# The MLP down projection of a hybrid decoder layer by one level of Strassen, and the second norm's transpose by DMA

## What was changed

Down is split into 2 x 2 blocks per half: 8 prompt tiles make two blocks of 4 tiles of rows, the contraction of 4096 makes two blocks of 2048, the output of 1024 columns two blocks of 512. Instead of eight block products (512 matmuls a half) seven are made (448), of sums and differences of the blocks. The products are added into f32 arrays in SBUF (`crow`), the sums of activation blocks are made on DVE (`asum`), and the sums of weight blocks are made once, in 16 units spread over earlier stages (`unit`), and kept in DRAM (`wd_d`), from which both halves load all seven weight operands. The sample tile is computed with four of these weight operands, again 64 matmuls. The rows of a tile are complete only after the last or the last but one product; `finish` then norms, adds and stores one tile after another, with two buffers `XL` for the residual; tile 15 is now the last. The weight buffers are laid out by a new allocator. The second norm's output is scaled with its gain on DVE, where ACT wrote it before, and is turned by one DMA transpose a tile in place of the eight TensorE transposes and the DVE copy.

```diff
+    def dma_t(self, q, out, in_, semkey, name="xpose"):
+        cnt = self.dma_cnt.get(semkey, 0) + 16
+        self.dma_cnt[semkey] = cnt
+        return self.add(q, lambda e: e.dma_start_transpose(out=out, in_=in_), reads=[in_], writes=[out],
+                        name=name, dma=(semkey, cnt))
...
+    w_dn = din("w_dn", [16, 128, 4, 512])
...
+    wd_d = nc.dram_tensor("wd_d", [7, 128, 16, 512], BF16, kind="Internal").ap()
...
-        MY = [arv(o + i * 4096, F32, [D]) for i in range(2)]
-        XL = [arv(o + 8192 + i * 4096, F32, [D]) for i in range(2)]
-        JUNK_D = arv(o + 16384, BF16, [D])
+        G2R = arv(o + 26624, F32, [D])
+        GPO = arv(O_G, F32, [D])
+        XL = [arv(o + i * 4096, F32, [D]) for i in range(2)]
+        JUNK_D = arv(o + 8192, BF16, [D])
...
-            P.act(HN[i % 2], x1, AF.Identity, scale=ss, name="hn")
+            P.stt("dve", HN[i % 2], x1, ss, G2R, ALU.mult, ALU.mult, name="hn")
+            P.dma_t("sp", htile(i), HN[i % 2], "tr%d" % (i % 2))
             if i + 3 < NT:
                 load_xr(i + 3)
-
-        def s_tr(i):
-            to_hT(HN[i % 2], i, C_G2)
...
-                    post += [lambda j=j: s_tr(j - 1)] if j else []
...
-                loads[("dn", half, b)] = dict(n=4)
+                loads[("up", half, b)] = dict(n=8192, lead=24 if half else 16)
...
-        def down_out(i, b2):
-            P.act(JUNK_D, pm, AF.Square, accum_out=ss, name="sq_mlp")
-            rstd_from(ss)
-            my = MY[i % 2]
-            P.stt("dve", my, pm, ss, GPO, ALU.mult, ALU.mult, name="mlpn")
-            touch(b2 + 1)
-            P.tt("pool", my, my, XL[i % 2], ALU.add, name="y")
-            P.dma("sp", ydst(i), my, "y%d" % (i % 2), name="ystore", is_output=True)
-
-        def load_xl(i):
-            P.dma("sp", XL[i % 2], x1_d[i, :, :], "xl%d" % (i % 2), name="x1load", deps=[x1_store[i]])
...
+        PRODS = [(3, "A11", 3), (4, "A22", 2), (1, "S1", 5), (2, "S2", 0), (5, "S5", 1), (7, "A12", 4), (6, "A21", 6)]
+        ADDS = {3: [(0, 1, "="), (1, 1, "=")], 4: [(0, 0, "="), (1, 0, "=")], 1: [(0, 0, "+"), (1, 1, "+")],
+                2: [(1, 0, "+"), (1, 1, "-")], 5: [(0, 1, "+"), (0, 0, "-")], 7: [(0, 0, "+")], 6: [(1, 1, "+")]}
+        SAMPLE = {3: ("x1", 1, "="), 4: ("x2", 0, "="), 2: ("xs", 0, "+"), 5: ("xs", 1, "+")}
+        HIGH = AR_BYTES
+        O_S1, O_S2, O_C1 = HIGH - 16384, HIGH - 32768, HIGH - 49152
+        BIG = {"S1": O_S1, "S5": O_S1, "S2": O_S2}
+        O_C = [[0, O_C1], [0, 16384]]
+        O_CS, O_XS = O_C1, O_C1 + 4096
...
+        def evict(dst, b, how):
+            src = PS[:, b, :]
+            if how == "=":
+                P.copy("act", dst, src, name="c0")
+            elif how == "+":
+                P.tt("dve", dst, src, dst, ALU.add, name="c+")
+            else:
+                P.tt("dve", dst, dst, src, ALU.subtract, name="c-")
+
+        def load_xl(i):
+            k = xl_at[i] = rot("xl", 2)
+            P.dma("sp", XL[k], x1_d[i, :, :], "xl%d" % k, name="x1load", deps=[x1_store[i]])
+
+        def crow(half, i):
+            l = i - HBASE[half] // 128
+            if l == 8:
+                return arv(O_CS, F32, [D])
+            return arv(O_C[half][l // 4], F32, [4, D])[:, l % 4, :]
+
+        def down_out(half, i):
+            c = crow(half, i)
+            ss = stat()
+            P.act(JUNK_D, c, AF.Square, accum_out=ss, name="sq_mlp")
+            rstd_from(ss)
+            P.stt("dve", c, c, ss, GPO, ALU.mult, ALU.mult, name="mlpn")
+            P.tt("pool", c, c, XL[xl_at[i]], ALU.add, name="y")
+            P.dma("sp", ydst(i), c, "y%d" % i, name="ystore", is_output=True)
+
+        def tail_out(half, i, b, s0):
+            c = crow(half, i)
+            lo, hi = c[:, 0:512], c[:, 512:1024]
+            s1 = stat()
+            P.tt("dve", hi, PS[:, b, :], hi, ALU.add, name="c+")
+            P.act(JUNK_D[:, 512:1024], hi, AF.Square, accum_out=s1, name="sq_l1")
+            P.act(s1, s1, AF.Sqrt, bias=s0, scale=1.0 / D, name="sqrt_l")
+            P.tt("dve", hi, hi, GPO[:, 512:1024], ALU.mult, name="gp1")
+            P.add("dve", lambda e: e.reciprocal(s1, s1), reads=[s1], writes=[s1], name="rstd")
+            xl = XL[xl_at[i]]
+            for hh, (v, q) in enumerate(((lo, "sp"), (hi, "act"))):
+                P.stt("dve", v, v, s1, xl[:, hh * 512:(hh + 1) * 512], ALU.mult, ALU.add, name="yl")
+                P.dma(q, ydst(i)[:, hh * 512:(hh + 1) * 512], v, "yl%d" % hh, name="ystore", is_output=True)
...
+        pend, st7, done_ctr, xl_at = [], {}, [0, 0], {}
+
+        def finish(half, order):
+            k = done_ctr[half]
+            done_ctr[half] += 1
+            down_out(half, order[k])
+            if k + 2 < len(order):
+                load_xl(order[k + 2])
...
-            for G in groups:
...
+                if half == 0 and f == 31:
+                    n_u0 = len(steps)
+                if half == 1 and f == 31:
+                    n_u1 = len(steps)
+            A = [[actT[:, k * 16:(k + 1) * 16, i * 512:(i + 1) * 512] for k in range(2)] for i in range(2)]
+            sv = lambda nm: arv(BIG[nm], BF16, [16, 512])
+            pre = {}
+
+            def asum(nm, x, y, op, q, half=half, A=A, sv=sv):
+                dst = sv(nm) if nm[0] == "S" else A[int(nm[1]) - 1][int(nm[2]) - 1]
+                r = slice(4 * q, 4 * q + 4)
+                P.tt("dve", dst[:, r, :], x[:, r, :], y[:, r, :], op, name="as" + nm)
+
+            SUMS = {3: ("S1", A[0][0], A[1][1], ALU.add), 4: ("S2", A[1][0], A[1][1], ALU.add),
+                    2: ("S5", A[0][0], A[0][1], ALU.add), 5: ("A12", A[0][1], A[1][1], ALU.subtract),
+                    7: ("A21", A[1][0], A[0][0], ALU.subtract)}
+            for pi, (p, an, bi) in enumerate(PRODS):
+                st = {}
+                tile_major = half == 1 and p in (6, 7)
+                for q in range(4):
+                    w = [("dn", half, p, qq) for qq in range(4)
+                         if tile_major or qq == q or (half == 1 and q == 0 and p in SAMPLE)]
+
+                    def fn(half=half, p=p, an=an, q=q, st=st, tile_major=tile_major, A=A, actT=actT, t0=t0,
+                           asum=asum, SUMS=SUMS, sv=sv):
+                        if p == 3 and q == 0 and half == 0:
+                            P.dma("sp", GPO, bcast(g_post_mlp), "gpo")
+                        wd = lambda c: arv(W.off[("dn", half, p, c // 4)], BF16, [4, 512])[:, c % 4, :]
+                        aop = sv(an) if an[0] == "S" else A[int(an[1]) - 1][int(an[2]) - 1]
+                        if q == 0 and half == 1 and p in SAMPLE:
+                            xn, nh, how = SAMPLE[p]
+                            xa = [actT[:, k * 16:(k + 1) * 16, 1024:1152] for k in range(2)]
+                            xs = arv(O_XS, BF16, [16, 128])
+                            src = {"x1": xa[0], "x2": xa[1], "xs": xs}[xn]
+                            b = bank()
+                            for c in range(16):
+                                P.mm(PS[:, b, :], src[:, c, :], wd(c), start=(c == 0), stop=(c == 15))
+                            evict(crow(1, 16)[:, nh * 512:(nh + 1) * 512], b, how)
+                            touch(b)
+                            if p == 4:
+                                P.tt("dve", xs, xa[0], xa[1], ALU.add, name="asXS")
+                        if tile_major:
+                            b = bank()
+                            for c in range(16):
+                                P.mm(PS[:, b, :], aop[:, c, q * 128:(q + 1) * 128], wd(c), start=(c == 0), stop=(c == 15))
+                            done = [(q, b)]
+                        else:
+                            if q == 0:
+                                st["b"] = [bank() for _ in range(4)]
+                            for c in range(4 * q, 4 * q + 4):
+                                for t in range(4):
+                                    P.mm(PS[:, st["b"][t], :], aop[:, c, t * 128:(t + 1) * 128], wd(c),
+                                         start=(c == 0), stop=(c == 15), signal=(c == 15 or (c % 4 == 3 and t == 3)))
+                            done = list(enumerate(st["b"])) if q == 3 else []
+                        if p in SUMS:
+                            nm, x, y, op = SUMS[p]
+                            asum(nm, x, y, op, q)
+                        base = HBASE[half] // 128
+                        for t, b in done:
+                            if half == 1 and p == 6 and t == 3:
+                                st["last"] = b
+                                continue
+                            for i, nh, how in ADDS[p]:
+                                evict(crow(half, base + 4 * i + t)[:, nh * 512:(nh + 1) * 512], b, how)
+                            touch(b)
+                        order = ([16] if half else []) + list(range(base, base + 8))
+                        if p == 7 and q == 0:
+                            for i in order[:2]:
```

(100 more changed lines are left out.)

92 lines of the change are left out of this document (46 added, 46 removed).

## What the kernel has to compute

```python
def rmsnorm(x, g):
    xf = x.astype(jnp.float32)
    r = lax.rsqrt(jnp.mean(xf * xf, axis=-1, keepdims=True) + EPS)
    return (xf * r * g.astype(jnp.float32)).astype(x.dtype)

def layer(x, ...):                      # D_MODEL 1024, D_FF 4096
    h = rmsnorm(x, g_pre_mix)
    p = h @ w_in                        # six column blocks of 1024
    ...                                 # gated causal convolution, multiscale pooling, gates
    x = x + rmsnorm(merged @ w_o, g_post_mix)
    h2 = rmsnorm(x, g_pre_mlp)
    f = jnp.square(jax.nn.relu(h2 @ w_up)) @ w_down
    x = x + rmsnorm(f, g_post_mlp)
```

## The kernel as it stood

| what | value |
|---|---|
| median time of 3 runs | 1002.69 us |
| the profiled execution, slowest core | span 1002.3 us |
| spans of the 8 cores | 999.5 to 1002.3 us |
| TensorE (PE) busy | 984.1 us, 98% |
| DVE, ACT, POOL busy | 478.5, 331.0, 87.4 us |
| share of PE in the chain that ended last | 93% |
| DMA moved | 114.48 MB |
| granted clock of each die | 0.995, 0.994 of 2.4 GHz |

### One profiled run, no edit

One profiled execution on the slowest core, in us unless ns is written; L12 is line 12 of the kernel. 1 busy time (PEld: TensorE's weight loads), 2 busy tenths in 40 slices (PEclk: granted clock), 3 DMA queues, 4 the chain that ended last, 5 costly groups with the idle time before them and its releaser, 6 DMA issues.

```text
span 1002.3 us, 15565 instructions; the slowest of 8 cores (999.5 to 1002.3 us)
## 1 busy us (share of the span) xinstructions
PE 984.1 (98%) x5470; PEld 486.3 (49%) x5470; DVE 478.5 (48%) x808; ACT 331.0 (33%) x664; POOL 87.4 (9%) x114
## 2 busy tenths in 40 slices
PE   7799999999999999999999999999999999999997
PEld 5554444444455445454544444444445555544443
DVE  3578756764667676777364546101114444301012
ACT  3444322223544453333355455101113333301011
POOL 2300000000000000000000001002131000002021
PEclk8899999999999999999999999999999999999999
DMA  8999954343444651325444647903189964312032
GB/s 180 219 250 171 195 116 85 63 79 72 113 110 102 148 117 32 64 45 127 88 128 107 145 107 138 198 21 126 51 176 194 184 112 85 55 31 97 30 127 84
DMA packets 26860, 114.48 MB, mean 114 GB/s; under 512 B 3360, under 2 KB 3616, under 8 KB 22432
## 3 DMA queue, kind: packets, MB, share of 16 engines
q0 software_dynamic: 13104, 65.54, 38.6%
q1 hardware_dynamic: 13392, 47.65, 14.1%
q10 hardware_dynamic: 288, 0.30, 0.1%
HBM read 160.01 MB, written 19.01 MB: 179 GB/s over the span
## 4 chain that ended last, share of the span: by engine, by line
PE 93%; DMA 2%; DVE 2%; issue 1%; ACT 1%; POOL 0%; DVEq 0%; ACTq 0%; SPq 0%; POOLq 0%
PE PS L138 92%; DMA AR<-x_p 1%; PE PS L142 1%; DMA AR<-w_a 1%; DVE AR L168 1%; ACT AR L155 1%; DVE AR L158 1%; POOL AR L129 0%; ACT STAT L155 0%; DVE AR L163 0%; DVE STAT L501 0%; DVEq L223 0%; DVE STAT L403 0%; ACTq L223 0%; DVE STAT L938 0%
## 5 line engine op out<-in xcount | busy, mean ns | idle before, releaser
L138 PE MATMUL PS<-AR 128*128 128x512 bf16 (+1 forms) x5096 | 956.4, 349 | 0.7 <-DVE AR L158 0.7
L138 PEld LDWEIGHTS PS<-AR 128*128 128x128 bf16 x5096 | 459.8, 99 | 479.1 <-issue 2.0
L155 ACT ACTIVATE AR<-PS 128x512 f32<-128x512 f32 (+3 forms) x222 | 130.0, 588 | 411.2 <-PE PS L138 384.6
L158 DVE TENSOR_TENSOR AR<-AR 128x512 bf16<-128x512 f32 (+7 forms) x264 | 169.2, 652 | 75.1 <-ACT AR L155 60.2
L158 DVE TENSOR_TENSOR AR<-PS,AR 128x512 f32<-128x512 f32 (+1 forms) x122 | 73.6, 611 | 88.4 <-PE PS L138 56.7
L403 DVE RECIPROCAL STAT<-STAT 128x1 f32<-128x1 f32 x50 | 8.0, 161 | 224.1 <-ACT STAT L155 223.6
L155 ACT ACTIVATE AR<-PS,CS 128x512 f32<-128x512 f32 (+1 forms) x80 | 48.9, 621 | 77.2 <-PE PS L138 66.5
L168 DVE SCALAR_TENSOR_TENSOR AR<-AR,CS 128x512 f32<-128x512 f32 (+1 forms) x80 | 53.7, 671 | 31.5 <-ACT AR L155 14.5
L158 DVE TENSOR_TENSOR AR<-WPG 128x512 bf16<-128x512 f32 x53 | 37.7, 711 | 52.9 <-ACT WPG L155 52.7
L158 POOL TENSOR_TENSOR AR<-AR 128x1024 f32<-128x1024 f32 x16 | 37.7, 2371 | 181.4 <-DVE AR L168 129.0
L155 ACT ACTIVATE AR<-AR,CS 128x512 f32<-128x512 f32 (+1 forms) x40 | 26.3, 658 | 82.1 <-DVE AR L158 66.1
(11 more groups left out here) (41 smaller groups left out, 147.8 us busy)
## 6 DMA issues: line engine op xcount, KB each, us to landing
AR<-x_p SPq DMA_DIRECT2D x32, 512.0 KB, 9.0
AR<-w_up POOLq DMA_DIRECT2D x16, 1024.0 KB, 11.4
AR<-w_down POOLq DMA_DIRECT2D x16, 1024.0 KB, 10.9
AR<-w_m POOLq DMA_DIRECT2D x16, 768.0 KB, 9.6
x_d<-AR SPq DMA_DIRECT2D x17, 512.0 KB, 5.5
AR<-x_d SPq DMA_DIRECT2D x17, 512.0 KB, 5.1
y_p<-AR SPq DMA_DIRECT2D x16, 512.0 KB, 3.9
AR<-w_a POOLq DMA_DIRECT2D x24, 256.0 KB, 13.9
```

Of the source, the lines that this page charges most:

```text
L138: return self.add("pe", lambda e: e.matmul(out, lhsT, rhs, start=start, stop=stop), reads=[lhsT, rhs], writes=[out], signal=sig, name="mm")
L155: return self.add("act", lambda e: e.activation(out, in_, func, **kw), reads=rd, writes=wr, name=name)
L158: return self.add(eng, lambda e: e.tensor_tensor(out, in0, in1, op), reads=[in0, in1], writes=[out], name=name)
```

## Forecast, written ahead of the run

The prediction took TensorE to bound the kernel, busy without a gap in the down stage. Its sum was 1002.7 - 36 + 2 (stalls) + 17 (end), written as 985; it predicted 984 us, range 972 to 993.

## Timing with the edit

Faster: a run takes 0.65% less time than it did.

The changed kernel took 996.04 us (median of 13 runs), the kernel before 1002.69 us. The ratio is 0.9935, with a 95% interval of 0.9914 to 0.9957: faster by 0.65%, about 6.6 us.

A forecast was written before the change was run, and what follows sets the result against it.

The forecast's parts named there:

- What leaves TensorE: Down stage and second norm: 128 matmuls fewer (27.4 us), transposes gone (7.7 us), some 1 us of waits; 36 us off.
- Stalls on TensorE: New DVE sums and DMA traffic lie mostly beside TensorE, DMA share 0.25 in the down stage; 2 us of stalls allowed.
- The end: Behind the last matmul: tiles 9 to 15 pass two residual buffers, 7.9 us a pair; about 23 us against 6, 17 back.
- The transposes by DMA: Second norm: TensorE transposes go, eight taking 0.45 us, 17 tiles giving 7.7 us, plus some 1 us of waits before them.

## Afterwards

### Why the prediction was wrong

The direction (a little faster) was right, the size was not: 984 us was forecast, 972 to 993 as the range, and 996.0 was measured. The main cause: about 37 us leave TensorE and 19 us come back behind the last matmul, where 36 and 17 had been forecast; but another 10.6 us come back because making the weight sums lets weights come late on the slowest core, and for this 2 us had been allowed. (The forecast's own sum, 1002.7 - 36 + 2 + 17, is 985.7; it was written as 985, and 984 was given.)

**What leaves TensorE, forecast at 36 us: right.** The forecast was 128 matmuls of 214 ns (27.4 us), 136 transposes (7.7 us) and 1 us of waits. With 12 of the 16 weight-sum units left out, so that nothing was late, the last matmul ended at a median of 958.3 us, against 995.1 us before: 36.8 us. The three best cores of the changed kernel itself end it at 957.9 to 958.4.

**Stalls on TensorE, allowed at 2 us: the step that failed.** The forecast argued that the new work lies beside TensorE, because DVE is half idle and the DMA share in the down stage is 0.25. In the down stage that was right, TensorE has no gap there. But the weight sums are not made in the down stage. They are made in the mixer and up stages, and there the DMA share was already 0.41 and 0.61 before; it went to 0.77 and 0.79. The 0.61 stood right above the 0.25 in the forecast's own rows, the 0.41 in the same trace: a share of the stage where the loads are used was taken for the one where they are made. On the slowest core of the profiled execution TensorE waited 7.2 us for late weights and 1.0 us for a norm, waits that the kernel before did not have, and behind the longest wait, 4.8 us, the granted clock was 0.50 for 3 us and 0.79 for 5 us. With 12 of the 16 units left out the time fell from 996.0 to 985.5 us, no core waited for weights after the first 31 us, and the spread of the cores fell from 11.5 to 3.5 us. That shows the cause, and its price, about 10.6 us. Making the same units earlier gave 1002.8 us: the waits moved from `w_up` to `w_m`. How much of it is the bytes, how much the sums on DVE and how much the order, in which a store, a load and a store follow each other through one buffer and two queues, is not told apart by this. The DMA transposes have a part in where it strikes: with them alone, and with them and four units, no core waited for `w_up` or `w_m` (with them alone, one core waited 2.5 us for a down weight); with all units and the transposes on TensorE none did either, but the transposes waited 3.6 to 7.8 us for their input. The DMA share between 480 and 650 us was 0.61 on the slowest core with the DMA transposes and four units, 0.64 to 0.66 on all cores with all units and no DMA transposes, and 0.78 to 0.88 with both. But the share alone does not say who waits: the two cores with the highest, 0.88 and 0.85, waited 0.5 and 1.1 us for `w_up`, the slowest core, with 0.79, waited 4.8 us.

**The slowest of eight.** A wait that strikes only some cores costs the metric nearly its whole size, and which core was the slowest differed from execution to execution. Before, the cores were 2.8 us apart, and reading one core was enough. The best core of the changed kernel gained 16.8 us (982.7 against 999.5), the slowest 8.1 us (994.2 against 1002.3), in one profiled execution of each.

**The end, forecast at 17 us more: near in size, partly by luck, and half right in cause.** Measured were 24.9 us against 5.8 us, 19 us more. The forecast gave the cause as two residual buffers, 7.9 us for each pair of tiles, so that the last residual lands 19 us after the last matmul. On the slowest core the adds of every second tile did start 7.5 to 7.8 us apart, and the last residual came 19.6 us after the last matmul, but most of these adds waited for DVE and not for a residual. With four buffers the end was 21.7 us, only 3.2 us less. What it left out is DVE: the norm multiply, which now reads two SBUF operands in place of PSUM and SBUF, took up to 3.5 us beside an add on POOL, 1.28 us without: each slow one that overlapped one such add ended 1.07 to 1.10 us after it, on every core, so DVE in effect waits for POOL to be done. With the adds on DVE and two buffers the end was 21.0 us, with both edits 18.9 us, with the norms spread over two products 19.7 us, and with these spread and four buffers 16.9 us. So no single cause makes the end: the queue of norms on DVE and the residual buffers are close to each other, and whichever is taken away, the other holds. The forecast came near the measured end by an argument that was true of the residual buffers only; that it did is luck. The Trainium skill's GPSIMD Engine Reference, section Specifications, says that GpSimd's SBUF interfaces are shared with VectorE, with contention for VectorE instructions that have two SBUF inputs; the trace agrees: before, the 33 multiplies with one operand in PSUM took 1.28 us on average, and one that started at 955.46, inside an add on POOL, also took 1.28 us.

**The transposes by DMA: right, and better than forecast within this change.** In the kernel before, taken alone, they gave 8.9 us (993.7 against 1002.6 us), where 8.7 us had been counted. With the Strassen product there and the transposes back on TensorE, the kernel took 1008.3 us, 12 us more than with them on DMA; its slowest core then waited 7.8 us for the transposes' input and 3.0 us for norms that came late, which the kernel before had only 1.2 us of. The two halves of the change are thus worth: transposes alone 8.9 us faster, Strassen product alone 5.8 us slower (1008.3 against 1002.5 us, ratio 1.0056, interval 1.0040 to 1.0072). The two do not simply add up (3.1 us by these two numbers, 6.6 us measured together), but by both the Strassen product alone does not pay. The forecast had counted on about the same from each: 8.7 us from the transposes and 8.4 us (27.4 - 2 - 17) from the Strassen product.

### What to carry to other kernels

When a transfer is added, look up the DMA share of the stage in which it is made, not only of the one that uses it, and count the chain of transfers through one buffer (load, store landed, next load); when all cores must be done, one late core pays for all. When sums move out of PSUM to SBUF, everything behind them (norm, residual, store) can only start with the last product: lay the way out over earlier products, and give it buffers, before counting the matmuls saved. If a forecast end rests on one limit, look at the next busiest engine in the same microseconds: two limits close together make each fix look smaller alone than it is together with the other. And when the cores spread, find out what the slowest one waits for: the mean DMA share did not tell which core would be late.

### What the runs showed of the hardware

- A multiply-multiply on DVE, 128x1024 f32 with both tensors in SBUF, took 1.28 us alone and 2.1 to 3.5 us while POOL added 128x1024 f32, and then ended 1.07 to 1.10 us after the add; the add on POOL took 2.34 to 2.36 us in most cases. The two groups of the changed kernel, by form, the second (the scaling for the transposes) in stages without POOL adds:

```profile
L174 DVE SCALAR_TENSOR_TENSOR AR<-AR,STAT 128x1024 f32<-128x1024 f32 x16 | 35.8, 2236 | 1.7 <-DVE STAT L433 0.2
L174 DVE SCALAR_TENSOR_TENSOR AR<-AR,STAT 128x1024 bf16<-128x1024 f32 x17 | 21.8, 1284 | 3.5 <-DVE STAT L433 1.4 <-DMA AR<-AR 1.3
L164 DVE TENSOR_TENSOR AR<-AR 128x2048 bf16<-128x2048 bf16 x41 | 49.0, 1253 | 0.0
```

- The third of these rows: a sum of bf16 blocks in SBUF took 1.25 us for 2048 elements, half of the 1.2 us per 1024 elements that the forecast had taken from f32 rows.
- On core 1 of the changed kernel a DMA transpose of 256 KB held the SP queue for 1.2 to 13.8 us (median 2.2 us), where most plain DMAs held it for 0.3 to 0.4 us. It landed after 3.1 to 30.5 us (median 9.5 us):

```profile
L139 SPq DMA_TRANSPOSE AR<-AR x17: 1222/2152/13797, 250.8 to 624.4; - x17
```

- After a wait of TensorE of 4.8 us its granted clock was 0.50 of 2.4 GHz for the next 3 us, 0.79 over the 5 us behind them, and then 1.00.
